# Two merges that end with their sums of squares, and a post-norm, a pre-norm and router logits in one block

## The chip, the cores and the metric

The kernel runs on one core of a Trainium2 chip. The metric is the device time of one execution in microseconds (us), the median of several runs. PE is TensorE, DVE VectorE, ACT ScalarE, POOL GpSimd, and SP the engine that issues the DMAs here.

## The reference

Two transformer blocks one after the other, over 256 tokens of 1024 features, all in float32. The parts around the change:

```python
# first block
mix_lat = (sigmoid(p11) * (y_a @ w_pa) + sigmoid(p12) * (y_b @ w_pb)) @ w_out
x  = x + g1 * mix_lat
h2 = rms_norm(x, norm2_g) * (1.0 + sc2) + sh2
x  = x + g2 * hier_moe(h2, ...)            # 32 experts
x  = rms_norm(x, final_norm_g)             # also modulated into the second block's input
# second block
mix_x = (g[:, :, 0] * f_branch + g[:, :, 1] * s_branch) @ w_out
hx = hx + g1 * rms_norm_2(mix_x, norm_mix_post)
h  = rms_norm_2(hx, norm_ffn_pre) * (1 + sc2) + sh2
aff = softmax(h @ w_router)                # 16 experts, each chooses 32 tokens
hx = hx + g2 * rms_norm_2(expert_choice_ffn(h, aff, ...), norm_ffn_post)
```

`rms_norm(x, g)` is `x * rsqrt(mean(x * x) + eps) * g`, the mean over the features of a token.

## The kernel before

Activations are kept with features on the partitions: `xT` is 8 tiles of 128 features x 256 tokens (KT = 8, SEQ = 256). A sum over features is therefore made on PE, as a product of a matrix of ones with the squares. PE multiplies float32 in two passes, so the trace has two records for a matmul of 256 columns.

The program is a row of stages with a barrier of all engines between them, and most stages are several blocks, each with an instruction list per engine and a border at its end. Engines meet through counting semaphores (`wait_ge`, `then_inc`). All large weights are read from HBM by DMAs on SP's queue; a ring of three slots of 2 MB each serves the stages up to the experts, and `ring.send` issues a block when the slot's `used` semaphore says that PE has drained its products. Within an expert stage the ring's slots become part of a larger set (8 in moe1, 9 in moe2), and SP issues a block's load whenever its slot was used up.

The stages in question, in their order:

- **merge1**, ending with `merge_out("merge1b", ...)`: 24 products of 256 tokens. The first 16 are the two branches, gated and added by DVE into `y`; the last 8 are `y @ w_out`, and DVE adds each, times a gain, to `xT` (line 1434).
- **router1**: `norm_modulate` calls `rms`, which squares on ACT (line 501), sums on PE (line 511), makes the mean on DVE (line 521), the root on ACT (line 503) and the reciprocal on DVE (line 523). DVE then scales (line 1457) and ACT shifts (line 1469). In the same block SP loads the second context (line 1501) and small tables, PE turns the context (line 1512) and ACT copies it out (line 1518), ahead of its shifts. The next block makes the router's logits (line 1543).
- **moe1**: 32 experts of the first block; SP's loads begin at line 1689.
- The second block's mixer, ending with **merge2**: the same `merge_out`, whose last 8 results DVE copies to `mix` (line 1436). Then `add_normed` runs `rms` over `mix`, and DVE scales (line 2503) and adds to `xT` (line 2506), all in a block of its own.
- **route2**: `rms` over `xT`, scaling and shift as above; beside it SP loads the router table (line 2544), a table of indices, and the blocks 3 to 8 of the experts (line 2548).
- **moe2**: logits with the tokens' columns stationary (line 2696), 16 transposes of h (line 2702), softmax on DVE and ACT (from line 2815), the affinities turned (line 2706), rows of affinities spread over the partitions (line 2613, in `row`), DVE's counts and selection (lines 2782 to 2791), zeroing of the accumulators (line 2714), the first expert's tokens gathered (line 2718). Then `gate(0)` is the first product with an expert's weights (line 2623); its drain frees the first slot, for which SP waits at line 2608.

## Time and profile before

| | us |
|---|---|
| median of 3 runs (2403.92 to 2410.29) | 2407.6 |
| the profiled execution | 2402.69 |
| its span in the profile | 2400.9 |
| PE busy | 2085.4 (87%) |
| DVE busy | 810.2 (34%) |
| ACT busy | 358.3 (15%) |
| POOL busy | 136.4 (6%) |
| mean DMA rate | 235 GB/s |

The profile is one execution, taken by the hardware profiler; times in it count from the span's start. Busy shares are averages over stages that differ much, so the stages around the change are read by themselves. PEclk is the granted TensorE clock, 1.00 for 2.4 GHz and 0.50 for 1.2 GHz. A matmul's record is one pass. "Idle before" is the time that an engine waited ahead of an instruction, and the arrow names what ended the wait.

### The profile page before, as it was taken

Reading aid. Unit: us, or ns where it says so; the run is one execution under the profiler, and the core shown is the slowest. Engines: PE = TensorE matmul, PEld = TensorE weight load, DVE = VectorE, ACT = ScalarE, POOL = GpSimd, SP = SyncE. Lnnn points to the kernel's source line nnn. Section 1 sums busy time; section 2 is a strip of 40 time slices with the busy share of each in tenths; the row PEclk is TensorE's granted clock in tenths of the full one; section 3 lists DMA queues with packets and bytes.
Section 4 is the critical chain, followed back from the end, with each engine's and each line's share of the span. In section 5 each row is a group of like instructions: output and inputs, shape, how many; then the busy total and the mean of one; then the engine's idle time right before and its main releaser. Section 6 shows DMA issues by size and latency. Waiting matters only on the chain. (4 is left out here: it accounts for less than half of the span.)

```text
span 2400.9 us, 26942 instructions
## 1 busy us (share of the span) xinstructions
PE 2085.4 (87%) x11064; PEld 1376.7 (57%) x11064; DVE 810.2 (34%) x1720; ACT 358.3 (15%) x599; POOL 136.4 (6%) x201
## 2 busy tenths in 40 slices
PE   6988998995899979888888799779999699888875
PEld 3477467642688865545455485547888555444433
DVE  4267157376744131111111224574111321111102
ACT  1122023001210031111111211102110211000001
POOL 0004004100100000000000100022000000000000
PEclk9999999986999989999999999889999799988987
DMA  8240250222077339999999922101424689999993
GB/s 318 105 176 1 92 201 1 84 102 106 15 284 262 140 100 430 430 429 432 429 432 428 396 90 70 70 1 47 140 88 160 276 339 428 428 429 428 428 429 159
DMA packets 112076, 564.16 MB, mean 235 GB/s; under 512 B 11037, under 2 KB 17889, under 8 KB 86885
## 3 DMA queue, kind: packets, MB, share of 16 engines
q1 hardware_dynamic: 111566, 562.56, 58.0%
q8 instruction: 77, 1.26, 0.2%
q14 instruction: 26, 0.21, 0.0%
q10 hardware_dynamic: 407, 0.13, 0.0%
HBM read 561.62 MB, written 1.05 MB: 234 GB/s over the span
## 5 line engine op out<-in xcount | busy, mean ns | idle before, releaser
L652 PE MATMUL ps<-arena 128*128 128x256 f32 (+1 forms) x2560 | 694.7, 432 | 29.4 <-PEq L336 15.4
L652 PEld LDWEIGHTS ps<-arena 128*128 128x128 f32 x2560 | 487.8, 192 | 227.2 <-issue 168.3
L2623 PE MATMUL ps<-arena 128*32 128x512 f32 x1024 | 140.3, 670 | 38.0 <-DMA arena<-in_w_e_up 33.8
L1953 PE MATMUL ps<-arena 128*128 128x256 f32 (+1 forms) x448 | 130.3, 452 | 5.9 <-DMA arena<-in_w_in 4.3
L1740 PE MATMUL ps<-arena 128*32 128x512 f32 x1024 | 123.6, 599 | 9.1 <-issue 9.0
L1782 PE MATMUL ps<-arena 128*128 128x256 f32 x512 | 127.6, 405 | 0.7 <-ACT arena L1830 0.7
L592 DVE SCALAR_TENSOR_TENSOR arena<-arena 128x512 f32<-128x512 f32 x168 | 123.8, 751 | 4.6
L1953 PEld LDWEIGHTS ps<-arena 128*128 128x128 f32 x448 | 86.6, 195 | 48.7 <-issue 34.1
L1782 PEld LDWEIGHTS ps<-arena 128*128 128x128 f32 x512 | 101.2, 203 | 16.1 <-ACT arena L1830 1.6
L2623 PEld LDWEIGHTS ps<-arena 128*32 128x32 f32 x1024 | 29.8, 117 | 126.2 <-issue 88.7
L1773 PE MATMUL ps<-arena 128*32 128x512 f32 x512 | 68.2, 603 | 32.3 <-ACT arena L1830 22.7
L2679 PE MATMUL ps<-arena 128*32 128x512 f32 x512 | 67.9, 639 | 21.1 <-DMA arena<-in_w_e_down 14.2
L1740 PEld LDWEIGHTS ps<-arena 128*32 128x32 f32 x1024 | 29.1, 109 | 80.1 <-issue 80.1
L2689 PE MATMUL ps<-arena 128*128 128x256 f32 x256 | 72.8, 448 | 0.7 <-ACT arena L2748 0.7
L2689 PEld LDWEIGHTS ps<-arena 128*128 128x128 f32 x256 | 57.1, 229 | 11.4 <-ACT arena L2748 1.6
L957 POOL TENSOR_TENSOR arena<-arena 128x128 f32<-128x128 f32 x112 | 57.9, 550 | 80.4 <-ACT arena L941 80.4
L1879 DVE TENSOR_TENSOR arena<-arena,ps 128x128 f32<-128x128 f32 x32 | 9.3, 290 | 157.0 <-ACT arena L1825 157.0
L1773 PEld LDWEIGHTS ps<-arena 128*32 128x32 f32 x512 | 10.9, 108 | 89.0 <-ACT arena L1830 51.7
L1830 ACT ACTIVATE arena<-ps 128x512 f32<-128x512 f32 x64 | 38.2, 597 | 132.3 <-PE ps L1773 132.3
L2679 PEld LDWEIGHTS ps<-arena 128*32 128x32 f32 x512 | 14.1, 112 | 74.4 <-issue 52.6
L1877 DVE COPY arena<-ps 128x512 f32<-128x512 f32 x32 | 22.2, 694 | 96.0 <-PE ps L1740 96.0
L1760 PEld LDWEIGHTS ps<-arena 128*128 128x128 f32 x256 | 31.0, 191 | 37.3 <-issue 37.3
(422 smaller groups left out, 2396.2 us busy)
## 6 DMA issues: line engine op xcount, KB each, us to landing
arena<-in_w_gate SPq DMA_DIRECT2D x34, 2048.0 KB, 25.5
arena<-in_w_in SPq DMA_DIRECT2D x33, 2048.0 KB, 7.8
arena<-in_w_up SPq DMA_DIRECT2D x33, 2048.0 KB, 27.0
arena<-in_w_down SPq DMA_DIRECT2D x32, 2048.0 KB, 23.4
arena<-in_w_e_gate SPq DMA_DIRECT2D x32, 2048.0 KB, 28.2
arena<-in_w_e_up SPq DMA_DIRECT2D x32, 2048.0 KB, 25.1
arena<-in_w_e_down SPq DMA_DIRECT2D x32, 2048.0 KB, 33.4
arena<-in_w_ada SPq DMA_DIRECT2D x12, 2048.0 KB, 9.1
```

The lines of the kernel that those rows point to most:

```text
L592: ins = dve.scalar_tensor_tensor(acc, w[:, k, :], c, acc, ALU.mult, ALU.add)
L652: ins = pe.matmul(self.ps[:, n % NBANK, 0:cols], lhsT(w, k), rhs(w, k), start=k == 0, stop=k == kt - 1)
L957: ins = pool.tensor_tensor(XK[i % 2][:, lev, :].rearrange("p (n two m) -> p n two m", two=2, m=m), by_half(G[i % 2][:, 0, lev, :], 0, (LEV ...
L1740: ins = pe.matmul(ps[q * CAP:(q + 1) * CAP, bank, :], x[:, 2 * q + i, :], mat(b, w)[:, 2 * q + i, :], start=i == 0, stop=i == 1, skip_grou ...
L1760: pe.matmul(ps[:, 2, f * CAP:(f + 1) * CAP], gq[:, f * P:(f + 1) * P], stack, start=True, stop=True)
L1773: ins = pe.matmul(ps[q * CAP:(q + 1) * CAP, 3, :], aT[:, q, :], mat(b, "down")[:, q, h * 512:(h + 1) * 512], start=True, stop=True, skip_g ...
L1782: ins = pe.matmul(acc(o), yq[:, o, :], selT[e % 2], start=False, stop=e == last, skip_group_check=True)
L1830: act.activation(yq[:, 4 * h:4 * h + 4, :], ps[:, 3, :].rearrange("p (o c) -> p o c", c=P), ACT.Copy).then_inc(dkept, 1)
L1953: ins = pe.matmul(ps[:, n % NBANK, 0:TOK if kind == "b" else SEQ], w[:, k, t % 4 * P:(t % 4 + 1) * P], cols[kind](k), start=k == 0, stop=k ...
L2623: ins = pe.matmul(ps[q * CAP:(q + 1) * CAP, n, :], xe[e // pair % 2][:, 4 * h + q, e % pair * CAP:(e % pair + 1) * CAP], mat(b)[:, q, n * ...
L2679: ins = pe.matmul(ps[q * CAP:(q + 1) * CAP, 3, :], aT[:, 4 * h + q, :], mat(b)[:, q, n * 512:(n + 1) * 512], start=h == 0, stop=h == 1, sk ...
L2689: ins = pe.matmul(acc(o), yq[:, o, :], selT[e % 2], start=False, stop=e == last, skip_group_check=True)
```

## The change

It does four things.

- `merge_out` now squares each of its last 8 results on ACT as soon as DVE has stored it, and PE adds the squares up among its own products: the matmul for tile t - 3 follows tile t. After the last tile the same block makes the mean, the root and the reciprocal. ACT's square root is called once at the block's head on a single column.
- router1's norm block takes this reciprocal (`ready`) and no longer calls `rms`: DVE scales, ACT copies and shifts, PE turns the context, SP loads. SP's list in it is as before.
- After merge2, the post-norm's scaling, the addition to `xT`, the pre-norm and the logits are one block in route2. DVE scales, GpSimd adds, ACT squares, PE sums, and then mean, root, reciprocal, scaling, shift. The logits are made tile by tile with the router's 16 columns stationary and h moving (8 matmuls of 256 columns), and ACT copies them out. SP's load of block 8 waits until the additions and the sum are done, since its slot holds `mix` and the squares.
- moe2 turns the 16 x 256 logits by two transposes, and turns h in two halves, with the affinities' transposes in between.

```diff
--- before.py
+++ after.py
@@ -1399,14 +1399,18 @@
         y = A.take(KT, SEQ)
         t2 = [A.take(SEQ) for _ in range(2)]
         tiles = [(lambda w, k, j=j: w[:, k, j * P:(j + 1) * P], lambda w, k, b=b: yT[b][:, k, :], SEQ, KT) for b in range(2) for j in range(4)]
-        self.merge_out("merge1b", [tiles[0:4]] * 2 + [tiles[4:8]] * 2, gates[2:4], y, t2, self.ends["experts1"],
+        C = Arena(self.arena_t, self.A.end - 2 * KT * CTX - CTX - 232, self.A.end)
+        self.norm2_rstd, norm2_sq, warm = C.take(SEQ), C.take(KT, SEQ), C.take(1)
+        self.merge_out("merge1b", [tiles[0:4]] * 2 + [tiles[4:8]] * 2, gates[2:4], y, t2, self.ends["experts1"], norm2_sq, self.norm2_rstd, warm,
                        gain=self.mod1[:, 16:24, 0])
 
-    def merge_out(self, name, branch_tiles, gates, y, t2, end, gain=None, store=None):
...
+        squared, summed, meaned, rooted = S("squared"), S("summed"), S("meaned"), S("rooted")
+        result = self.xT if store is None else store
...
+                def add_square(k):
+                    pe.wait_ge(squared, k + 1)
+                    ins = pe.matmul(ps[:, 6, 0:SEQ], self.ones, sq[:, k, :], start=k == 0, stop=k == KT - 1)
+                    if k == KT - 1:
+                        ins.then_inc(summed, 1)
                 n = self.products(pe, branch_tiles, made, freed)
                 pe.wait_ge(ydone, KT)
-                self.products(pe, [tiles(y)] * 2, made, freed, first=n)
+                for t in range(KT):
+                    if t % 4 == 0:
+                        w, used = ring.take(pe)
+                    pe.wait_ge(freed, n + t - NBANK + 1)
+                    for k in range(KT):
+                        ins = pe.matmul(ps[:, (n + t) % NBANK, 0:SEQ], w[:, k, t % 4 * P:(t % 4 + 1) * P], y[:, k, :],
+                                        start=k == 0, stop=k == KT - 1)
+                    ins.then_inc(made, 1)
+                    if t % 4 == 3:
+                        pe.drain().then_inc(used, 1)
+                    if t >= 3:
+                        add_square(t - 3)
+                for k in range(KT - 3, KT):
+                    add_square(k)
+
+            @block.scalar
+            def _(act):
+
+                act.activation(warm, self.ones[:, 0:1], ACT.Sqrt)
+                for k in range(KT):
+                    act.wait_ge(freed, 2 * KT + k + 1)
+                    act.activation(sq[:, k, :], result[:, k, :], ACT.Square).then_inc(squared, 1)
+                act.wait_ge(meaned, 1)
+                act.activation(rstd, rstd, ACT.Sqrt).then_inc(rooted, 1)
 
...
+                if before:
+                    before(dve)
...
+                dve.wait_ge(summed, 1)
+                dve.tensor_scalar(rstd, ps[:, 6, 0:SEQ], 1.0 / D, EPS, ALU.mult, ALU.add).then_inc(meaned, 1)
+                dve.wait_ge(rooted, 1)
+                dve.reciprocal(rstd, rstd)
 
     def norm_modulate(self, name, src, dst, gain_col, scale, shift, A, pe_after=None, dve_after=None, act_each=None,
-                       beside=None, act_before=None):
-
-        rstd, sq, g = A.take(SEQ), A.take(KT, SEQ), A.take(KT)
+                       beside=None, act_before=None, ready=None):
+
+        g = A.take(KT)
...
-        self.rms(name, src, KT, SEQ, rstd, sq, before=gains, after=scaling, act_after=shifting if shift is not None or act_each else None,
-                 pe_after=pe_after, beside=beside)
+        rstd = ready
+        with self.nc.Block() as block:
...
+            @block.tensor
+            def _(pe):
+                pe_after(pe)
+
+            @block.scalar
+            def _(act):
+                shifting(act)
+
+            @block.vector
+            def _(dve):
+                gains(dve)
+                scaling(dve)
 
 
...
+                           pe_after=turn_context, beside=loads, act_before=keep_context, ready=self.norm2_rstd)
...
+        y, t2 = A.take(KT, SEQ), [A.take(SEQ) for _ in range(2)]
+
...
+        self.more_slots = [B.take(4096) for _ in range(6)]
+        self.mix_rstd, self.mix_gain, self.ffn_gain, warm = B.take(SEQ), B.take(KT), B.take(KT), B.take(1)
+        C = Arena(self.arena_t, self.A.end - 4096 - 288, self.A.end)
+        self.mix, self.mix_sq = C.take(KT, SEQ), C.take(KT, SEQ)
...
+
+        def gains(dve):
+            dve.tensor_tensor(self.mix_gain, self.P_("mix_post"), self.mod2[:, 16:24, 0], ALU.mult)
+            dve.scalar_tensor_tensor(self.ffn_gain, self.mod2[:, 32:40, 0], 1.0, self.P_("ffn_pre"), ALU.add, ALU.mult)
...
+                       self.ends["experts2"], self.mix_sq, self.mix_rstd, warm, store=self.mix, before=gains)
...
+        with nc.Block() as block:
...
+                sp.dma_start(self.wr2, d["w_router_2"].rearrange("(k p) n -> p k n", p=P)).then_inc(loaded, 16)
+                sp.dma_start(self.iota2, d["k_iota"][:, 0:CAP]).then_inc(loaded, 16)
+                for b in range(3, 9):
+                    if b == 8:
+                        sp.wait_ge(added, KT)
+                        sp.wait_ge(summed, 1)
+                    t, e = self.expert_block(b)
+                    sp.dma_start(self.more_slots[b - 3].rearrange("p (k c) -> p k c", c=D), src[t][e]).then_inc(self.loaded_at[b], 16)
+
             @block.gpsimd
             def _(pool):
+                for k in range(KT):
+                    pool.wait_ge(scaled, k + 1)
+                    pool.tensor_tensor(x[:, k, :], x[:, k, :], mix[:, k, :], ALU.add).then_inc(added, 1)
...
 
-            @block.sync
-            def _(sp):
-                sp.dma_start(self.wr2, d["w_router_2"].rearrange("(k p) n -> p k n", p=P)).then_inc(loaded, 16)
-                sp.dma_start(self.iota2, d["k_iota"][:, 0:CAP]).then_inc(loaded, 16)
-                for b in range(3, 9):
-                    t, e = self.expert_block(b)
-                    sp.dma_start(self.more_slots[b - 3].rearrange("p (k c) -> p k c", c=D), src[t][e]).then_inc(self.loaded_at[b], 16)
-        self.norm_modulate("ffn_pre", self.xT, self.h2, self.P_("ffn_pre"), self.mod2[:, 32:40, 0], self.mod2[:, 24:32, 0],
-                           norm_area, beside=beside)
...
+            def _(act):
+                for k in range(KT):
+                    act.wait_ge(added, k + 1)
+                    act.activation(sq[:, k, :], x[:, k, :], ACT.Square).then_inc(squared, 1)
+                act.wait_ge(meaned, 1)
+                act.activation(rstd, rstd, ACT.Sqrt).then_inc(rooted, 1)
+                for k in range(KT):
+                    act.wait_ge(normed, k + 1)
+                    act.activation(h2[:, k, :], h2[:, k, :], ACT.Identity, bias=self.mod2[:, 24 + k, 0:1]).then_inc(shifted, 1)
+                act.wait_ge(lmade, 1)
+                act.activation(self.logitsT[0:E2, :], self.ps[0:E2, 1, 0:SEQ], ACT.Copy)
+
+            @block.tensor
+            def _(pe):
+                for k in range(KT):
+                    pe.wait_ge(squared, k + 1)
+                    ins = pe.matmul(self.ps[:, 0, 0:SEQ], self.ones, sq[:, k, :], start=k == 0, stop=k == KT - 1)
+                ins.then_inc(summed, 1)
+                pe.wait_ge(loaded, 32)
+                for k in range(KT):
+                    pe.wait_ge(shifted, k + 1)
+                    ins = pe.matmul(self.ps[0:E2, 1, 0:SEQ], self.wr2[:, k, :], h2[:, k, :], start=k == 0, stop=k == KT - 1)
+                ins.then_inc(lmade, 1)
...
+            @block.vector
+            def _(dve):
+                for k in range(KT):
+                    dve.scalar_tensor_tensor(mix[:, k, :], mix[:, k, :], self.mix_gain[:, k:k + 1], rstd, ALU.mult, ALU.mult
+                                             ).then_inc(scaled, 1)
+                dve.wait_ge(summed, 1)
+                dve.tensor_scalar(rstd, self.ps[:, 0, 0:SEQ], 1.0 / D, EPS, ALU.mult, ALU.add).then_inc(meaned, 1)
+                dve.wait_ge(rooted, 1)
+                dve.reciprocal(rstd, rstd).then_inc(inverted, 1)
+                dve.wait_ge(inverted, 1)
+                for k in range(KT):
+                    dve.scalar_tensor_tensor(h2[:, k, :], x[:, k, :], self.ffn_gain[:, k:k + 1], rstd, ALU.mult, ALU.mult
+                                             ).then_inc(normed, 1)
...
-                pe.wait_ge(self.loaded2, 32)
+                def turn_h(ks):
+                    for k in ks:
+                        if k >= 4:
+                            pe.wait_ge(hkept, k - 3)
+                        for c in range(2):
+                            ins = pe.transpose(ps[:, 4 + k % 4, c * P:(c + 1) * P], self.h2[:, k, c * P:(c + 1) * P], self.ident)
+                        ins.then_inc(hturned, 1)
                 for c in range(2):
-                    for k in range(KT):
-                        ins = pe.matmul(ps[:, c, 0:E2], self.h2[:, k, c * P:(c + 1) * P], self.wr2[:, k, :], start=k == 0, stop=k == KT - 1)
+                    ins = pe.transpose(ps[:, c, 0:E2], self.logitsT[0:E2, c * P:(c + 1) * P], self.ident[0:E2, 0:E2])
...
+                turn_h(range(4))
                 pe.wait_ge(amade, 1)
                 for c in range(2):
                     ins = pe.transpose(ps[0:E2, 2, c * P:(c + 1) * P], aff[:, c, :], self.ident)
                 ins.then_inc(aturned, 1)
+                turn_h(range(4, KT))
                 pe.wait_ge(akept, 1)
                 for r in range(4):
                     row(r, ps[:, 3 - r // 2, r % 2 * SEQ:(r % 2 + 1) * SEQ])
```

## Rows read from the trace of the kernel before

**Rows 1.** windows, moe1 and moe2: us, busy PE/PEld/DVE/ACT/POOL, PEclk, DMA share, GB/s

```profile
1000.00:1010.00 10.00, 9.43 (x71) 5.93 (x74) 2.00 (x6) 0.88 (x2) 0.00 (x0) 1.00 1.02 433
...
2200.00:2210.00 10.00, 6.38 (x57) 2.47 (x59) 2.31 (x4) 0.00 (x0) 0.00 (x0) 1.00 1.00 426
```

**Rows 2.** timeline, merge1b to moe1: start, us, engine, line, operation, [idle before <-releaser]

```profile
845.44 14.05 PE L652 MATMUL ps<-arena 128*128 128x256 f32 x64 [0.26 <-issue]
...
859.53 0.48 DVE L1434 SCALAR_TENSOR_TENSOR arena<-ps,arena 128x256 f32<-128x256 f32 x1 [2.97 <-PE ps L652]
...
860.76 0.88 SPq L1501 DMA_DIRECT2D arena<-in_ctx  x2
...
865.03 0.42 DVE L521 TENSOR_SCALAR arena<-ps 128x256 f32<-128x256 f32 x1 [4.05 <-PE ps L511]
...
865.94 1.75 DVE L523 RECIPROCAL arena<-arena 128x256 f32<-128x256 f32 x1 [0.48 <-ACT arena L503]
...
869.89 3.37 PE L1512 MATMUL ps<-arena 128*128 128x128 f32 x16 [4.89 <-DMA arena<-in_ctx]
...
873.78 3.29 ACT L1469 ACTIVATE arena<-arena 128x256 f32<-128x256 f32 x8
...
877.36 7.01 PE L1543 MATMUL ps<-arena 128*128 128x36 f32 x32 [4.11 <-PEq L494]
...
897.30 0.33 SPq L1689 DMA_DIRECT2D arena<-in_w_up  x1
```

**Rows 3.** DMA issues of 840 to 900 us, then of 0 to 40 us: count, KB, us to landing

```profile
arena<-in_ctx SPq DMA_DIRECT2D x2, 512.0 KB, 8.1
...
arena<-in_ctx SPq DMA_DIRECT2D x2, 512.0 KB, 4.4
```

**Rows 4.** timeline, the end of merge2 to moe2's first freed slot

```profile
1873.90 0.42 DVE L1436 COPY arena<-ps 128x256 f32<-128x256 f32 x1 [3.03 <-PE ps L652]
...
1878.92 0.42 DVE L521 TENSOR_SCALAR arena<-ps 128x256 f32<-128x256 f32 x1 [4.04 <-PE ps L511]
...
1881.61 3.25 DVE L2503 SCALAR_TENSOR_TENSOR arena<-arena 128x256 f32<-128x256 f32 x8
...
1888.26 0.38 SPq L2544 DMA_DIRECT2D arena<-in_w_router  x1
...
1888.75 6.42 PE L511 MATMUL ps<-arena 128*128 128x256 f32 x16 [9.87 <-ACT arena L501]
...
1909.27 3.65 PE L2702 MATMUL ps<-arena 128*128 128x128 f32 x16
...
1909.47 0.19 DVE L2815 TENSOR_REDUCE arena<-ps 128x2 f32<-128x32 f32 x1 [6.39 <-PE ps L2696]
...
1913.86 3.78 PE L2613 MATMUL ps<-arena 16*128 16x256 f32 x8 [0.50 <-DVE arena L2822]
...
1917.56 5.67 PE L2714 MATMUL ps<-arena 128*128 128x512 f32 x8
...
1919.79 0.29 DVE L2791 TENSOR_TENSOR arena<-arena 128x128 f32<-128x128 f32 x1
...
1927.44 3.96 PE L2623 MATMUL ps<-arena 128*32 128x512 f32 x32 [0.69 <-ACT arena L2762]
...
1929.44 0.33 SPq L2608 DMA_DIRECT2D arena<-in_w_e_up  x1
```

**Rows 5.** GpSimd's products by line: ns min/median/max, first and last start, shape

```profile
L1536 POOL TENSOR_TENSOR arena<-arena x8: 615/615/617, 877.4 to 881.4; 128x256 f32<-128x256 f32 x8
...
L2313 POOL TENSOR_TENSOR arena<-short_numbers,arena x32: 825/1015/2337, 1578.9 to 1647.6; 128x384 f32<-128x384 f32 x32
```

**Rows 6.** timeline, VectorE in ssd: two products without GpSimd, then two beside it

```profile
1599.98 1.02 DVE L2354 TENSOR_TENSOR arena<-arena 128x384 f32<-128x384 f32 x2
...
1605.28 1.86 DVE L2354 TENSOR_TENSOR arena<-arena 128x384 f32<-128x384 f32 x2 [2.85 <-ACT arena L2322]
```

**Rows 7.** window of 1 us of TensorE: us, PE busy (x), PEclk, DMA share, GB/s

```profile
1902.00:1903.00 1.00, 0.55 (x3) 0.50 0.92 393
```

27 lines of the change are left out of this document (12 added, 15 removed).

## The prediction

> **What bounds the kernel now.** I read the page's slices first and then the stages one by one in tables of windows. The two expert stages, moe1 (about 897 to 1368 us) and moe2 (about 1927 to 2378), take some 920 of the 2400.9 us, and in both the DMA engines are busy all the time at about 430 GB/s [rows 1]. A block of weights is 2048 KB, so it takes 2.097 MB / 0.429 MB per us = 4.89 us. Such a stage ends when its stream of blocks ends, and the stream begins at a fixed event: in moe1 with SP's first load at the head of the stage (897.30, [rows 2]), in moe2 when the first product with an expert's weights, gate(0), frees a slot (1929.44, [rows 4]). So whatever brings these two events forward brings the end forward by the same time, and whatever delays them delays it. The change lies right ahead of each. There I read the timeline in order of time: from the end of merge1b through router1's norm [rows 2], and from the end of merge2 through both norms and the logits to gate(0) [rows 4]. In both stretches the engines wait for each other in turn; nothing is full, so the work here is a chain of latencies, summed below.
>
> **Part 1: the sum of squares inside the merge.** Before, eight squares, eight ones-matmuls, the mean, the root and the reciprocal come after a block border. After, the matmul for tile t-3 is put behind tile t, so four of the eight lie ahead of the last tile and four behind it. PE is dense there (64 records in 14.05 us [rows 2], two records per matmul, so 0.44 us per matmul), so these four delay the last tile by 4 x 0.44 = 1.76 us. They cannot stall PE on a square: DVE's step and ACT's square take under 1 us together and have three tiles' time. Behind the last tile come the 0.26 us that PE needs at a weight block's border [rows 2], and four more matmuls, 1.76 us; the last square is ready before its turn. The mean, which started at 865.03, 5.50 us after DVE's last step at 859.53, starts at 859.53 + 1.76 + 0.26 + 1.76 + 0.05 = 863.36: 1.7 us earlier. The same in merge2: 1873.90 + 3.83 = 1877.7 against 1878.92, 1.2 us earlier [rows 4]. The square root's table load lies under the products, where ACT waits; it lay under the matmuls before.
>
> **Part 2: router1, where the change costs.** From the mean to the end of the reciprocal it is 865.94 + 1.75 - 865.03 = 2.66 us [rows 2]. That now comes ahead of the block border, so the border is reached at 863.36 + 2.66 = 866.0, not 860.02. The border itself takes 0.74 us (860.02 to 860.76). Behind it stand SP's loads of the second context: first issue at 866.75 instead of 860.76, 6.0 us later. And this load is what the stage waits for now: PE begins to turn the context at 869.89, having waited for it, ACT's copies follow, then ACT's eight shifts, and these end at 873.78 + 3.29 = 877.07, after which the logits start at 877.36 [rows 2]. DVE's scaling was long done, so the reciprocal that comes early helps nobody. How long does the later load take? Before, it stood behind a 2 MB block of the ring and took 8.1 us; at the start of the kernel, in an empty queue, the same size took 4.4 us [rows 3]. The ring's last block is issued about 861.3 and over at about 868, when the context's data would begin. I take 4.4: 866.75 + 0.44 (second issue) + 4.4 + 0.1 = 871.7, **1.8 us later** than 869.89. Ends: 1.0, if it lands a little quicker, and 6.0, if it takes as long as before. Behind it nothing changes, so moe1's first load and its whole stream move by +1.8.
>
> **Part 3: merge2 to the logits.** Reciprocal done at 1877.7 + 2.66 = 1880.4, border 0.73, so route2 begins at 1881.1 instead of 1888.26: 7.2 us earlier, because eight scalings and eight additions have moved behind it. SP's loads of six expert blocks move with it (the last one now waits for the additions and the sum; five blocks of 4.89 us are queued ahead of it, so nobody waits for that).
> Then DVE scales (3.25 / 8 = 0.41 us each [rows 4]) while GpSimd adds (0.615 us each when alone [rows 5]). Do they overlap? In ssd, two DVE products of two SBUF operands took 1.02 us with GpSimd idle and 1.86 us beside GpSimd's two [rows 6]: nearly no overlap. One after the other they take 3.25 + 8 x 0.62 = 8.2 us, until 1889.3; with full overlap the last addition ends at 1881.1 + 0.5 + 4.96 = 1886.6. I take 1889.2. By the Trainium skill's page "SBUF — State Buffer", section "SBUF: two separate sides", a DVE instruction with two SBUF inputs and a reading GpSimd instruction hold a common port pair in turn, and the loser blocks wholly. That speaks against this pairing; by it the stretch takes the full 8.2 us, and without it 5.5.
> The square's matmul starts some 0.5 us after its operand (1888.26 to 1888.75 [rows 4]) and takes 0.5 to 0.8: sums at 1890.4, reciprocal done at 1893.1. The first scaled, shifted tile reaches PE after 0.41 + 0.41 + 0.1, at 1894.0. **Here the clock decides.** With the router's columns stationary there are eight matmuls over 256 columns instead of sixteen over 16. In the trace of before, PE is granted 1.2 GHz at this place [rows 7], after having idled, and sixteen records of that size took 6.42 us there, 0.80 per matmul [rows 4]. At 0.80 the logits end at 1900.4, at 0.44 at 1897.5. Add ACT's copy (0.45, by its shifts' 0.41), the border (0.73) and two small transposes (0.6, by the 0.23 of one transpose in [rows 4] and a handover): DVE's first maximum at 1902.2 or 1899.3 instead of 1909.47, that is -7.3 or -10.2. Both ends stay for the range. I take 1 us of the 2.9, as the row of before is the nearest and the logits are denser than what ran there: -8.3.
>
> **Part 4: moe2's head.** Before, the row matmuls started 4.39 us after the first maximum (1913.86), and PE had sixteen transposes of h in between, 3.65 us [rows 4], with the affinities' own two behind them. Now the affinities' stand between the two halves. That saves between nothing and half the sixteen (1.8); I take 0.6, since the second half still stands ahead of the rows. From there to gate(0) it is 13.6 us. Its longest piece is four row matmuls and eight zeroing records on PE, the latter 5.67 us at 0.71 us each from 1917.56 [rows 4]. At the full clock they would not be the last, and DVE's selection would be, done at 1919.79 + 0.29 = 1920.1, against the end of the zeroing at 1917.56 + 5.67 = 1923.2: 3.1 us less. Since dense matmuls and transposes now follow one another closely, I take half of it, 1.5. Sum of parts 3 and 4: -8.3 - 0.6 - 1.5 = -10.4, and I keep **-10.7**, between it and the -13.1 that the overlap of DVE and GpSimd would give, and near the first. The six blocks, 29.3 us from about 1883, have landed by 1912.5, before gate(0) frees the first slot at 1929.44 - 10.7 = 1918.7, so the stream is not held by them.
>
> **Sum.** +1.8 - 10.7 = -8.9, so the profiled execution, 2402.69 us (span 2400.9), would take 2393.8. It lies 4.9 below the median of the runs, 2407.6, which gives 2398.7: **2398.5**.
>
> **The rivals.**
> *The clock stays up and the engines overlap.* +1.8 - 10.2 - 0.6 - 3.1 = -12.1, and with the overlap of part 3 another 2.7: -14.8. From the median, 2395.5 to 2392.8. For it: PE is dense until 1877.7, and idles under 5 us before the sums. Against it: 1.2 GHz in all this stretch before [rows 7].
> *The clock stays down, or the context lands late.* All at 1.2 GHz: +1.8 - 7.3 - 0.6 = -6.1, 2401.5. A context that takes 8 us again: 6.0 - 10.7 = -4.7, 2402.9. Either is within 0.3% of before.
> *GpSimd becomes the bound.* The longest GpSimd product in ssd, beside DVE, took 2.34 us [rows 5]. If each of the eight additions took that, the stretch would be 18.7 us instead of 8.2: -8.9 + 10.5 = +1.6, **2409.2, slower**. It decides from 8.9 / 8 = 1.1 us more per addition on, so from 2.1 us. Against it: those were 384 columns beside long DVE instructions; here it is 256 beside 0.41 us ones.
>
> **How the numbers follow.** Forecast 0.53, fast rival 0.16, slow clock or late context 0.25, GpSimd as bound 0.06. The range, 2391.5 to 2404, holds the forecast with its ends and most of both neighbours. Against 0.3% (7.2 us, about what a measurement of this kernel can tell from no change; the bound is 2400.4): faster 0.53 + 0.16 = 0.69; same 0.25 + 0.03; slower 0.03, the half of the last rival in which an addition takes 3 us.
>
> **What would show it.** In the changed kernel: the mean of merge2 2.1 us after DVE's last copy (5.0 before); the context's turn about 1.8 us later than before and moe1's first load with it; GpSimd's additions about 1 us apart; 0.8 or 0.44 us per logits matmul; from merge2's last copy to the first freed slot 1918.7 - 1875.7 = 43 us (55.5 before); moe1's and moe2's streams at the same rate as before. It is wrong if a stream does not follow its first event, if the context's load lands at another time than 4 to 5 us after its issue, or if PE's clock in the new chain is not a mix of the two levels.

## The result, and the profile after

| | us |
|---|---|
| before, median of 5 runs (2402.4 to 2410.29) | 2403.92 |
| after, median of 5 runs (2391.4 to 2393.97) | 2392.91 |
| ratio, 95% interval | 0.9948 [0.9935, 0.9960] |
| profiled execution after (its span) | 2391.9 (2390.1) |
| PE / DVE / ACT / POOL busy in it | 2090.6 / 809.2 / 361.4 / 141.7 |

The changed kernel is 11.0 us faster by the medians, 0.46%; the ratio of the runs, 0.9948, makes it 0.52%. The forecast was 2398.5: faster, but 5.6 us too high in its level. The engines are busy for as long as before, within 6 us; what is new lies in the two stretches ahead of moe1 and moe2.

**Ahead of moe1.** Timeline of the changed kernel, merge1b to moe1's first load (start, us, engine, line, operation, idle before and releaser), answering to [rows 2]:

```profile
863.56 0.48 DVE L1466 SCALAR_TENSOR_TENSOR arena<-ps,arena 128x256 f32<-128x256 f32 x1 [3.40 <-PE ps L1433]
...
865.66 0.42 DVE L1474 TENSOR_SCALAR arena<-ps 128x256 f32<-128x256 f32 x1 [1.62 <-PE ps L1423]
...
866.57 1.75 DVE L1476 RECIPROCAL arena<-arena 128x256 f32<-128x256 f32 x1 [0.48 <-ACT arena L1451]
...
869.08 0.80 SPq L1551 DMA_DIRECT2D arena<-in_ctx  x2
...
874.69 3.42 PE L1562 MATMUL ps<-arena 128*128 128x128 f32 x16 [9.07 <-DMA arena<-in_ctx]
...
878.64 3.29 ACT L1505 ACTIVATE arena<-arena 128x256 f32<-128x256 f32 x8
...
882.22 7.01 PE L1593 MATMUL ps<-arena 128*128 128x36 f32 x32 [4.11 <-PEq L1507]
...
902.53 0.33 SPq L1739 DMA_DIRECT2D arena<-in_w_up  x1
```

The mean comes 2.1 us after DVE's last step (5.5 before), and the reciprocal is done at 868.3, ahead of the border. It helps nobody: PE stands idle for 9.07 us until the context is there, whose load is issued only behind the border, at 869.08, and is usable 5.6 us later. ACT's shifts, the logits and moe1's first load follow at the distances of before, within 0.4 us.

**Ahead of moe2.** Timeline of the changed kernel, merge2's last copy to the first freed slot, answering to [rows 4]:

```profile
1876.87 0.43 DVE L1468 COPY arena<-ps 128x256 f32<-128x256 f32 x1 [3.46 <-PE ps L1433]
...
1878.97 0.42 DVE L1474 TENSOR_SCALAR arena<-ps 128x256 f32<-128x256 f32 x1 [1.68 <-PE ps L1423]
...
1882.36 5.55 DVE L2647 SCALAR_TENSOR_TENSOR arena<-arena 128x256 f32<-128x256 f32 x8 [0.73 <-PEq L336]
...
1882.93 6.07 POOL L2611 TENSOR_TENSOR arena<-arena 128x256 f32<-128x256 f32 x8 [232.86 <-DVE arena L2647]
...
1890.24 0.42 DVE L2650 TENSOR_SCALAR arena<-ps 128x256 f32<-128x256 f32 x1 [2.32 <-PE ps L2636]
...
1894.11 5.30 PE L2641 MATMUL ps<-arena 128*16 128x256 f32 x16 [3.91 <-ACT arena L2628]
...
1901.11 0.13 DVE L2922 TENSOR_REDUCE arena<-ps 128x2 f32<-128x32 f32 x1
...
1904.28 2.99 PE L2719 MATMUL ps<-arena 16*128 16x256 f32 x8
...
1907.20 6.04 PE L2821 MATMUL ps<-arena 128*128 128x512 f32 x8
...
1909.43 0.29 DVE L2898 TENSOR_TENSOR arena<-arena 128x128 f32<-128x128 f32 x1
...
1913.08 3.68 PE L2825 MATMUL ps<-arena 128*128 128x64 f32 x32
...
1919.45 0.33 SPq L2714 DMA_DIRECT2D arena<-in_w_e_up  x1
```

From the last copy (line 1468) to the first freed slot (line 2714) it is 42.6 us, 55.5 before. DVE's eight scalings took 5.55 us (3.25 alone, [rows 4]) beside GpSimd's eight additions, which took 6.07, 0.76 each (0.58 alone by the same measure: eight in 4.61 us at line 1536 of the kernel before; the 0.615 of [rows 5] is the length of one record, and records overlap). The zeroing (line 2821) is no faster than before, 6.04 us against 5.67, so the gather (line 2825) waits for it until 1913.08, although DVE's selection was ready at 1909.7.

**Where the 11 us are.** I cut each profile at four places of the code: the start of DVE's last addition into `y` in each merge (line 1440 before, 1472 after), moe1's first load, and the first freed slot in moe2. What lies outside the two stretches is the same code in both kernels.

| profile | merge1b to moe1 | merge2 to freed slot | all the rest |
|---|---|---|---|
| before | 66.68 | 84.45 | 2249.8 |
| after | 69.48 | 73.09 | 2247.5 |
| difference | +2.80 | -11.36 | -2.3 |

The two stretches give -8.56 of the profiled -10.8. The rest is 2.3 us shorter without a change of its code. It is a sum of larger pieces: +2.4 us up to merge1b's last addition, +2.5 in moe1 (to the sum of squares behind it), -6.4 in the mixer, -0.8 behind the freed slot. The eleven later profiles, below, have it between 2245.6 and 2254.4, so one profile's whole span can't resolve a few us, while the stretches repeat within 0.6 us where their code is the same.

### The profile page after: what moved, and what is told of

It reads as the page before. It is cut to its first block and busy times, and to the rows that moved or that the text cites. A ratio compares the mean times of both kernels' runs of the same rounds, so it can differ in the third digit from the quotient of the medians.

```text
span 2390.1 us, 26905 instructions
## 1 busy us (share of the span) xinstructions
PE 2090.6 (87%) x11050; PEld 1379.9 (58%) x11050; DVE 809.1 (34%) x1712; ACT 361.4 (15%) x602; POOL 141.7 (6%) x209
## 5 line engine op out<-in xcount | busy, mean ns | idle before, releaser
L652 PE MATMUL ps<-arena 128*128 128x256 f32 (+1 forms) x2304 | 637.8, 438 | 27.0 <-PEq L336 15.3
L652 PEld LDWEIGHTS ps<-arena 128*128 128x128 f32 x2304 | 439.9, 192 | 216.0 <-issue 165.7
L2003 PE MATMUL ps<-arena 128*128 128x256 f32 (+1 forms) x448 | 127.5, 445 | 3.4 <-DMA arena<-in_w_in 1.8
L1832 PE MATMUL ps<-arena 128*128 128x256 f32 x512 | 128.6, 407 | 0.7 <-ACT arena L1880 0.7
L1832 PEld LDWEIGHTS ps<-arena 128*128 128x128 f32 x512 | 102.2, 205 | 16.3 <-ACT arena L1880 1.6
L2003 PEld LDWEIGHTS ps<-arena 128*128 128x128 f32 x448 | 85.1, 191 | 44.8 <-issue 33.3
L2729 PEld LDWEIGHTS ps<-arena 128*32 128x32 f32 x1024 | 29.4, 116 | 123.3 <-issue 86.5
L2795 PE MATMUL ps<-arena 128*128 128x256 f32 x256 | 82.0, 491 | 0.7 <-ACT arena L2855 0.7
L1790 PEld LDWEIGHTS ps<-arena 128*32 128x32 f32 x1024 | 29.3, 110 | 81.0 <-issue 81.0
L2795 PEld LDWEIGHTS ps<-arena 128*128 128x128 f32 x256 | 63.6, 254 | 14.2 <-ACT arena L2855 1.6
L1823 PEld LDWEIGHTS ps<-arena 128*32 128x32 f32 x512 | 10.9, 108 | 88.7 <-ACT arena L1880 51.7
L1433 PE MATMUL ps<-arena 128*128 128x256 f32 x256 | 57.1, 380 | 2.0 <-DVE arena L1472 2.0
L1433 PEld LDWEIGHTS ps<-arena 128*128 128x128 f32 x256 | 48.4, 190 | 9.3 <-DVE arena L1472 2.8
```

Of the source, the lines that this page charges most:

```text
L652: ins = pe.matmul(self.ps[:, n % NBANK, 0:cols], lhsT(w, k), rhs(w, k), start=k == 0, stop=k == kt - 1)
L1433: ins = pe.matmul(ps[:, (n + t) % NBANK, 0:SEQ], w[:, k, t % 4 * P:(t % 4 + 1) * P], y[:, k, :], start=k == 0, stop=k == KT - 1)
L1790: ins = pe.matmul(ps[q * CAP:(q + 1) * CAP, bank, :], x[:, 2 * q + i, :], mat(b, w)[:, 2 * q + i, :], start=i == 0, stop=i == 1, skip_grou ...
L1823: ins = pe.matmul(ps[q * CAP:(q + 1) * CAP, 3, :], aT[:, q, :], mat(b, "down")[:, q, h * 512:(h + 1) * 512], start=True, stop=True, skip_g ...
L1832: ins = pe.matmul(acc(o), yq[:, o, :], selT[e % 2], start=False, stop=e == last, skip_group_check=True)
L2003: ins = pe.matmul(ps[:, n % NBANK, 0:TOK if kind == "b" else SEQ], w[:, k, t % 4 * P:(t % 4 + 1) * P], cols[kind](k), start=k == 0, stop=k ...
```

## The experiments

Each was timed in five rounds against the kernel before on the same chip. The stretches are read from the profile of each.

| kernel | median | before there | ratio [95%] | to moe1 | to freed slot | rest |
|---|---|---|---|---|---|---|
| e1_router1_only | 2405.91 | 2404.08 | 1.0009 [0.9999, 1.0018] | 69.60 | 83.93 | 2249.5 |
| e2_route2_only | 2391.65 | 2404.08 | 0.9949 [0.9930, 0.9969] | 67.14 | 73.09 | 2249.7 |
| e3_context_early | 2385.03 | 2404.08 | 0.9921 [0.9907, 0.9936] | 62.19 | 73.10 | 2252.9 |
| e4_clock_kept | 2392.32 | 2404.08 | 0.9949 [0.9931, 0.9966] | 69.50 | 69.83 | 2254.4 |
| e5_additions_on_dve | 2395.14 | 2405.73 | 0.9952 [0.9933, 0.9971] | 69.52 | 72.71 | 2251.3 |
| e6_tokens_stationary | 2395.64 | 2405.73 | 0.9965 [0.9954, 0.9976] | 69.54 | 73.91 | 2248.1 |
| e7_before_context_early | 2396.65 | 2405.73 | 0.9964 [0.9951, 0.9977] | 61.16 | 84.46 | 2253.2 |
| e8_early_and_clock | 2386.15 | 2405.73 | 0.9920 [0.9904, 0.9935] | 62.24 | 69.83 | 2253.2 |
| e9_fill_before_rows | 2381.63 | 2404.94 | 0.9899 [0.9884, 0.9914] | 62.24 | 69.66 | 2252.0 |
| e10_route2_and_context | 2383.31 | 2404.94 | 0.9908 [0.9895, 0.9922] | 61.08 | 73.10 | 2245.6 |
| e11_all_parts | 2378.28 | 2404.30 | 0.9890 [0.9873, 0.9906] | 61.08 | 69.76 | 2247.7 |

**The two halves, one at a time.** e1 takes the new merge and norm for merge1b and router1 alone, and merge2 as before; e2 the reverse. In e1, against the kernel before:

```diff
-        self.merge_out("merge1b", ..., gain=self.mod1[:, 16:24, 0])
+        self.merge_summed("merge1b", ..., norm2_sq, self.norm2_rstd, warm, gain=self.mod1[:, 16:24, 0])
-        self.norm_modulate("norm2", ..., act_before=keep_context)
+        self.norm_ready("norm2", ..., act_before=keep_context, ready=self.norm2_rstd)
```

> Only the first half of the change: merge1b sums its squares and router1's norm takes the finished reciprocal; merge2, route2 and moe2 stay as before. Theory A (the later load of the second context costs what the profile of the changed kernel shows locally, and moe1 hands it on): from DVE's last step of the branches in merge1b to moe1's first load 2.8 us longer than before (69.9 instead of 67.1), span and time +2 to +3 us against before, unless dips of the granted clock in unchanged stages hide it. Theory B (moe1 or the mixer behind it absorbs a late start, since the profile after lost 3.9 us again between moe1's first load and merge2): locally also +2.8, but the time equals before within 1 us.

In e2, against the changed kernel:

```diff
-        self.merge_out("merge1b", ..., norm2_sq, self.norm2_rstd, warm, gain=self.mod1[:, 16:24, 0])
+        self.merge_plain("merge1b", ..., gain=self.mod1[:, 16:24, 0])
-        rstd = ready
+        self.rms(name, src, KT, SEQ, rstd, sq, before=gains, after=scaling, act_after=shifting ...)
```

> Only the second half: merge2 sums its squares, one block with GpSimd's additions and the column-stationary logits, the new order in moe2; merge1b and router1 as before. Theory A: first result of merge2's last group to the first freed slot 11.4 us shorter than before, and the time 11 to 13 us under before, so 2 to 3 us under the changed kernel. Theory B: 11 us under before, the same as the changed kernel.

The first half alone costs 2.9 us in its stretch, and the time of the kernel is at best unchanged (the interval begins at 0.9999). The second half alone is as fast as the whole change, and its stretch is the same 73.09. So the whole gain is the second half's. Whether the delay ahead of moe1 is handed on (theory A), these times can't tell: e1's 1.8 us more lie between the two theories, and e2 is 1.3 us, not 2 to 3, under the changed kernel. The profiles say more. From moe1's first load to the sum of squares behind moe1 it is 475.6 us in the changed kernel and 475.5 in e1, 473.0 before: moe1 is no shorter for a late start. And on average the five kernels with the late load (the changed one, e1 and, below, e4 to e6) start moe1 at 903.2 and reach merge2's last addition into `y` at 1849.0 us, the six below with the context early (e3, e7 to e11) at 895.7 and 1842.0. So 7.0 of 7.5 us arrive, though single profiles lie up to 4.4 us off these averages.

**Does the late context cost it?** e3 is the changed kernel with the second context loaded at the head of the block that ends merge1, into a buffer of its own.

```diff
             @block.sync
             def _(sp):
+                if first:
+                    first(sp)
                 ring.send(sp, end)
...
-                for i in range(2):
-                    sp.dma_start(xin[:, i, :], d["ctx_2"][0, i * P:(i + 1) * P, :]).then_inc(xl, 16)
```

> The changed kernel with the two loads of the second context issued at the head of merge1b's last block, into a place of their own, instead of behind its border. Theory A (in router1 the context's load is what ends last): TensorE turns the context at the head of the norm block, ACT's shifts end some 7 us after that head instead of 12.8, the logits start 5 to 5.5 us sooner, the stretch to moe1's first load is about 2.5 us shorter than before (64.5 instead of 67.1), and the time is 5 us under the changed kernel. Rival (the small tables behind it on SP's queue end nearly as late): the logits move by 3 us or less.

The stretch was 7.3 us shorter than in the changed kernel, where 5.4 were expected (69.9 to 64.5, counted from 0.46 us earlier than here), and the ratio fell from 0.9948 to 0.9921, some 6.5 us. Timeline of e3 from merge1b's last result to the logits:

```profile
865.35 0.48 DVE L1475 SCALAR_TENSOR_TENSOR arena<-ps,arena 128x256 f32<-128x256 f32 x1 [3.40 <-PE ps L1442]
...
868.36 1.75 DVE L1485 RECIPROCAL arena<-arena 128x256 f32<-128x256 f32 x1 [0.48 <-ACT arena L1460]
...
870.92 1.94 PE L1569 MATMUL ps<-arena 128*128 128x128 f32 x16 [3.50 <-PEq L336]
...
873.50 3.30 ACT L1514 ACTIVATE arena<-arena 128x256 f32<-128x256 f32 x8
...
877.10 7.01 PE L1600 MATMUL ps<-arena 128*128 128x36 f32 x32 [4.24 <-PEq L1516]
```

PE turns the context as soon as the block begins, and in 1.94 us instead of 3.42.

**Was it late before, too?** e7 is the kernel before with that one edit; its norm squares in router1 as ever.

```diff
-        self.merge_out("merge1b", ..., gain=self.mod1[:, 16:24, 0])
+        self.merge_out("merge1b", ..., gain=self.mod1[:, 16:24, 0], first=context)
```

> The kernel before, with one edit: the second context is loaded at the head of the block that ends merge1, into a buffer of its own, and no longer at the head of router1's norm. The norm's squares stay in router1. Read over the stretch from DVE's last branch addition of merge1 to moe1's first load (66.68 us before, 69.48 changed, 62.19 in the changed kernel with the context early). Theory A: what sets this stretch is when the context lands, in all three; the squares among merge1's products add next to nothing, so this kernel takes 61.5 to 62.5 us there, some 4.5 to 5 less than before, and the median falls by about 5 against the kernel before. Theory B: in the kernel before, the norm's own chain covers the context's load, and only the merged squares made it late; then this kernel stays at 66 to 67 us and at the time of before.

The stretch is 61.16 us, 5.5 less than before and 1 us less than in e3. Timeline of e7:

```profile
862.86 0.48 DVE L1443 SCALAR_TENSOR_TENSOR arena<-ps,arena 128x256 f32<-128x256 f32 x1 [2.97 <-PE ps L652]
...
868.16 1.91 PE L1519 MATMUL ps<-arena 128*128 128x128 f32 x16
...
869.27 1.75 DVE L523 RECIPROCAL arena<-arena 128x256 f32<-128x256 f32 x1 [0.49 <-ACT arena L503]
...
871.07 3.26 DVE L1466 SCALAR_TENSOR_TENSOR arena<-arena 128x256 f32<-128x256 f32 x8
...
871.59 3.30 ACT L1478 ACTIVATE arena<-arena 128x256 f32<-128x256 f32 x8 [0.40 <-DVE arena L1466]
...
875.18 6.16 PE L1550 MATMUL ps<-arena 128*128 128x36 f32 x28 [5.11 <-PEq L494]
```

Here PE turns the context while the norm's mean is made, and ACT's copies lie beside the reciprocal; the shifts start 0.5 us after the scaling. From merge1b's last step to the logits it is 12.3 us; in e3 it is 11.8 (865.35 to 877.10), but behind a last tile that four sums have delayed by 1.6. So the squares among merge1's products cost 1.0 us once the context is early, and 2.8 us when it isn't. What held this place in the kernel before was the context's load, not the norm. e10, below, repeats it: 61.08.

**What the second engine brings.** e5 puts the eight additions on DVE, each one tile behind its scaling.

```diff
-                    pool.wait_ge(scaled, k + 1)
-                    pool.tensor_tensor(x[:, k, :], x[:, k, :], mix[:, k, :], ALU.add).then_inc(added, 1)
...
+                    if k:
+                        dve.wait_ge(scaled, k)
+                        dve.tensor_tensor(x[:, k - 1, :], x[:, k - 1, :], mix[:, k - 1, :], ALU.add).then_inc(added, 1)
```

> The changed kernel with the eight additions after merge2 moved from GpSimd to DVE, each one tile behind its scaling. Read over the stretch from DVE's last branch addition of merge2 to the first freed slot in moe2 (73.09 us in the changed kernel). Theory A: two engines that share one path to SBUF give little; beside each other scales and additions took 6.6 us there, and on DVE alone they are 8 x (0.41 + 0.35) = 6.1 us, so the stretch is 0.3 to 0.8 us shorter (72.3 to 72.8). Theory B: GpSimd's share does relieve DVE, and one engine alone needs at least the 8.2 us of the prediction, so the stretch is 1.3 to 2 us longer (74.4 to 75.1). Either is below what the times of the runs can tell; the profile decides.

72.71 us: 0.4 less than with GpSimd, as theory A has it. Timeline of e5, one scaling and its neighbours, and the mean:

```profile
1890.09 0.42 DVE L2647 TENSOR_TENSOR arena<-arena 128x256 f32<-128x256 f32 x1
...
1890.43 0.48 DVE L2643 SCALAR_TENSOR_TENSOR arena<-arena 128x256 f32<-128x256 f32 x1
...
1890.83 0.42 DVE L2647 TENSOR_TENSOR arena<-arena 128x256 f32<-128x256 f32 x1
...
1893.70 0.42 DVE L2651 TENSOR_SCALAR arena<-ps 128x256 f32<-128x256 f32 x1 [1.39 <-PE ps L2632]
```

A pair takes 0.74 us on DVE alone (1890.09 to 1890.83) and 0.76 with GpSimd adding (6.07 / 8). The two engines together are no quicker than the one.

**The logits' form, and the clock.** e6 makes the logits as before, in moe2, with the tokens' columns stationary; the rest of the change stays.

```diff
-                ins = pe.matmul(self.ps[0:E2, 1, 0:SEQ], self.wr2[:, k, :], h2[:, k, :], start=k == 0, stop=k == KT - 1)
...
-                    ins = pe.transpose(ps[:, c, 0:E2], self.logitsT[0:E2, c * P:(c + 1) * P], self.ident[0:E2, 0:E2])
+                    for k in range(KT):
+                        ins = pe.matmul(ps[:, c, 0:E2], self.h2[:, k, c * P:(c + 1) * P], self.wr2[:, k, :], start=k == 0, stop=k == KT - 1)
```

> The changed kernel with the logits made as before, in moe2, sixteen matmuls of 16 columns with the tokens' columns stationary; all else of the change stays. Theory A: the router's columns as stationary side are worth the difference of the two paths from the start of the pre-norm's scaling to the first maximum, 11.6 us in the kernel before and 8.2 in the changed one, so the stretch from merge2's last branch addition to the first freed slot grows from 73.1 to about 76.5 us, and the median by about 3.4. Theory B: at the lower granted clock the wide matmuls save nothing, the gain of this half came from the missing blocks alone, and the stretch stays within 0.7 us of 73.1.

The stretch grew by 0.8 us only, close to theory B, but for another reason than it names. Timeline of e6 from the logits to the gather:

```profile
1898.28 6.98 PE L2802 MATMUL ps<-arena 128*128 128x16 f32 x32 [7.32 <-PEq L336]
...
1905.30 0.19 DVE L2917 TENSOR_REDUCE arena<-ps 128x2 f32<-128x32 f32 x1 [6.39 <-PE ps L2802]
...
1909.11 2.07 PE L2712 MATMUL ps<-arena 16*128 16x256 f32 x8
...
1911.11 3.70 PE L2816 MATMUL ps<-arena 128*128 128x512 f32 x8
...
1914.19 0.29 DVE L2893 TENSOR_TENSOR arena<-arena 128x128 f32<-128x128 f32 x1
...
1914.65 3.68 PE L2820 MATMUL ps<-arena 128*128 128x64 f32 x32
```

Counted from merge2's mean, the first maximum did come 3.4 us later than in the changed kernel (25.58 against 22.14), as theory A says. But then the rows took 2.07 us instead of 2.99 and the zeroing 3.70 instead of 6.04, so that 2.6 of the 3.4 came back. Windows of PE (us, busy and records, PEclk, DMA share, GB/s), first e6 at its logits, rows and zeroing:

```profile
1899.00:1905.00 6.00, 6.00 (x30) 0.50 1.00 429
1909.20:1911.00 1.80, 1.80 (x8) 0.97 0.94 401
1911.20:1914.50 3.30, 3.30 (x8) 1.00 0.97 412
```

and the changed kernel at its logits, behind them, at its rows, its zeroing and its gather:

```profile
1894.00:1899.00 5.00, 4.89 (x15) 0.66 0.99 426
1899.50:1900.50 1.00, 0.00 (x0) 1.00 1.08 459
1904.30:1907.00 2.70, 2.70 (x9) 0.65 1.01 431
1907.50:1911.50 4.00, 4.00 (x5) 0.50 1.03 438
1912.50:1916.00 3.50, 3.50 (x29) 1.00 0.55 229
```

In e6 the logits run at 1.2 GHz without a gap, and the clock rises at about 1909.3, as the rows begin. In the changed kernel it is 0.66 at the logits and 1.00 behind them; it falls at about 1905.1, within the rows, and rises again at about 1912.0, a microsecond ahead of the gather. So the low clock of the logits is not simply handed on to the zeroing. Nor do its dense records alone bring the clock up in e6: in the kernel before, the same 32 records and the transposes behind them kept PE busy from 1902.5 to 1913.3 at 0.50, and the rows and most of the zeroing still followed at 0.50, until about 1921.6. What the other form loses in the rows and the zeroing is shown by e6; why the clock falls there is not.

**Keeping the clock.** e4 is the changed kernel; it fills PE's idle places between merge2's last product and the logits with products whose result nothing reads: six at the end of merge2's block, the others in route2's.

```diff
                 for k in range(KT - 3, KT):
                     add_square(k)
+                if busy:
+                    busy(pe, 6)
...
+                self.busy(pe, 4)
                 for k in range(KT):
+                    if k:
+                        self.busy(pe, 1, P)
                     pe.wait_ge(squared, k + 1)
...
                 ins.then_inc(summed, 1)
+                self.busy(pe, 8)
```

> The changed kernel with extra products on TensorE into an unused bank while it would idle: six after merge2's sums, four at the head of route2's block, a short one before each of its sums, eight between the sums and the logits; nothing reads them. Theory (1.2 GHz is what stretches the logits and the zeroing): granted clock 1.00 through both, logits 3.5 us instead of 5.3, zeroing 3.5 instead of 6.0, first freed slot 3 to 5 us sooner, the time 3 to 5 us under the changed kernel. Rival (the logits are paced by ACT's shifts, the gathering by DVE's selection, and the clock does not matter): under 1.5 us, or a loss where the extra products delay a sum.

The stretch fell by 3.3 us. Timeline of e4, logits, rows, zeroing:

```profile
1901.26 3.61 PE L2651 MATMUL ps<-arena 128*16 128x256 f32 x16 [0.45 <-ACT arena L2634]
...
1909.76 1.99 PE L2729 MATMUL ps<-arena 16*128 16x256 f32 x8
...
1911.67 5.40 PE L2831 MATMUL ps<-arena 128*128 128x512 f32 x8
```

The logits took 3.61 us instead of 5.30 and the rows 1.99 instead of 2.99, yet the zeroing was slow again, 5.40 us. The median did not show the 3.3 us: the rest of that profile is the longest of all. Whether the added products lengthen the rest, one profile can't tell; it is 2253.2 us in e8, which has them, and 2252.9 in e3, which has not.

e8 joins the two edits of e3 and e4, with no other.

> The changed kernel with both earlier edits: the second context loaded early, and products that nothing reads on TensorE's idle places ahead of the logits after merge2. If the two stretches add up, they are 62.2 and 69.8 us, 7.3 and 3.3 less than in the changed kernel, and the median comes to 2385.0 - 3.3 = about 2382, the fastest of all. If the dummy products bring a dip of the granted clock elsewhere instead, the stretches are as short but the median stays at 2385 or above.

The stretches add up (62.24 and 69.83). The median, 2386.15, is not below e3's, taken on another chip with another kernel before (2405.73); by the ratios, 0.9920 and 0.9921, the step from e3 to e8 is not resolved. e9 fills the place ahead of the rows as well, with six more such products.

```diff
                 ins.then_inc(lmade, 1)
+                self.busy(pe, 4)
...
                 turn_h(range(4))
+                for i in range(2):
+                    pe.matmul(ps[:, 3, SEQ:2 * SEQ], self.ones, self.h2[:, i, :], start=True, stop=True, skip_group_check=True)
                 pe.wait_ge(amade, 1)
```

> The changed kernel with the second context loaded early and the dummy products ahead of the logits after merge2 (69.83 us from merge2's last branch addition to the first freed slot), and now also six dummy products, which nothing reads, between the logits and the affinities' transposes, where TensorE idles. With the tokens' columns stationary, 32 dense records stood there, and after them the rows took 2.07 us and the zeroing 3.70 us; in the kernels with the router's columns stationary the zeroing took 5.4 to 6.0. Theory A: the idle places between the logits and the rows lower the clock for the zeroing; filled, the zeroing takes 3.7 us, selection ends last instead, and the stretch is 67.3 to 68.3 us. Theory B: the rows themselves, with 16 of 128 rows at work, lower it; the zeroing stays at 5.4 us and the stretch at 69.5 to 70.

Timeline of e9, the filling, the first transposes, rows, zeroing, selection, gather:

```profile
1895.06 1.99 PE L2566 MATMUL ps<-arena 128*128 128x256 f32 x8
...
1897.81 0.27 PE L2826 MATMUL ps<-arena 16*128 16x16 f32 x2 [0.75 <-PEq L336]
...
1901.53 1.99 PE L2738 MATMUL ps<-arena 16*128 16x256 f32 x8
...
1903.45 3.70 PE L2842 MATMUL ps<-arena 128*128 128x512 f32 x8
...
1906.52 0.29 DVE L2919 TENSOR_TENSOR arena<-arena 128x128 f32<-128x128 f32 x1
...
1906.99 3.68 PE L2846 MATMUL ps<-arena 128*128 128x64 f32 x32
```

The zeroing takes 3.70 us and the gather follows the selection at once, so the rows do not lower the clock by themselves (theory B). But four of the products end the block only at 1897.05, and the border behind it starts that much later, so the stretch is 69.66, a gain of 0.2, where 1.5 to 2.5 were expected.

**The parts together.** e10 leaves router1's norm as before, keeps the half after merge2, and loads the context early; e11 adds e5, e4, and three filling products instead of six.

The line of e10 that differs from e2, and the one of e11 that differs from e9's filling:

```diff
-        self.merge_plain("merge1b", ..., gain=self.mod1[:, 16:24, 0])
+        self.merge_plain("merge1b", ..., gain=self.mod1[:, 16:24, 0], first=context)
...
-                self.busy(pe, 4)
+                self.busy(pe, 1)
```

> Only the half of the change after merge2, with router1's norm as in the kernel before, and the second context loaded early. If the squares among merge1's products bring nothing once the context is early, the stretch from merge1's last branch addition to moe1's first load is 61.2 us, as in the kernel before with the context early, against 62.2 with the squares merged; after merge2 it is 73.1, as in the changed kernel. Together 5.5 + 11.4 = 16.9 us less than in the kernel before, a ratio of about 0.993, the same as the changed kernel with the context early or a little better. If the merged squares are worth the 1.7 us that the prediction gives them, the first stretch is 63 us or more.

> The parts that the runs favoured, together: only the half of the change after merge2, router1's norm as in the kernel before, the second context loaded early, the eight additions on DVE, dummy products ahead of the logits, and three (not six) between the logits and the affinities' transposes. If the stretches add up: 61.1 us from merge1's last branch addition to moe1's first load; after merge2 69.8, less 0.4 for the additions, less 1 to 1.6 for the zeroing at the full clock when the filling no longer delays the block's end, so 67.8 to 68.5. Against the kernel before that is 5.6 + 16.2 = some 21.8 us, a ratio near 0.991. If the filling again costs at the border what it gains in the zeroing, the second stretch stays at 69.3 to 69.7.

e10 has 61.08 and 73.10 us, to 0.1 what the parts gave alone. e11 has 61.08 and 69.76: with one filling product at the border instead of four the block ends early, but the zeroing is back at 5.40 us, and the stretch is no better than e8's 69.83, although the additions are on DVE. This speaks against theory A of e9: between the logits and the rows PE has the same single idle place in e11 as in e9, 0.75 us at the border, and the zeroing still takes as long as in e4 and e8, where PE idles there twice (1.16 and 0.90 us). What sets the clock at this place stays open. e11 is the fastest of all: its ratio of 0.9890 against 0.9948 of the changed kernel is 14 us, of which the stretch ahead of moe1 gives 8.4. That the times fall by more than the stretches (26.0 us against 5.6 + 14.7 for e11, 9.1 against 5.5 for e7) is not explained by any row; the profiled execution of e7 was the slowest of its seven runs (2400.91, median 2396.65), so part of it is which execution was profiled.

## Why the prediction was right and wrong

**The level failed, not the sign.** The step that failed is "It lies 4.9 below the median of the runs, 2407.6, which gives 2398.7". That median was the middle of three runs that lay 6.4 us apart. Two more runs brought it to 2403.92, and the later groups of 17, 18, 9 and 7 runs had 2404.08, 2405.73, 2404.94 and 2404.30. So the base was some 2 to 4 us too high, and against 2403.92 the forecast of 2398.5 is a gain of 5.4 us, half of the 11.0 measured. The profiled execution, 2402.69, from which the sum was made, was nearer; its own end, 2393.8, is 0.9 above the median measured. The remaining 1.9 of the 5.6 us (11.0 gained against 9.1) are, as far as the profiles show, not in the two stretches, whose -8.56 is 0.3 from the -8.9 forecast, but in the rest of the program, which no edit touches (2.3 there), and one profile of each kernel can't tell these from the scatter of the rest.

**The sum came out near because its terms err against each other.** In moe2's stretch, counted from merge2's last copy (1875.7 in the forecast, 1876.87 measured):

| us after the last copy | forecast | measured |
|---|---|---|
| merge2's mean | 2.1 | 2.1 |
| last addition done | 13.5 | 12.1 |
| second reciprocal done | 17.4 | 16.0 |
| first maximum | 25.5 | 24.2 |
| rows start | 29.3 | 27.4 |
| first freed slot | 43.0 | 42.6 |

- **Part 1** held in both merges: the mean is 1.80 us sooner after the last branch step in merge1b (forecast 1.7) and 1.32 in merge2 (1.2), and the four sums delay the last tile by 1.6 (1.76).
- **Part 2** had the mechanism, with its size off: moe1's first load is 2.8 us later in its stretch, not 1.8, within its ends (1.0 and 6.0). The load was issued when reckoned (869.08, less the 2.43 us by which merge1b's last addition already came later, 833.05 against 830.62, is 866.65; forecast 866.75), but it took 5.6 us from there to the first turn instead of 4.9, and another 0.4 us came behind the logits, where 16 records (line 1603) took 4.76 us instead of 3.63. The 0.6 to 0.7 us too little are a misread row: the 4.4 of [rows 3] is the median of two loads, which landed 3.8 and 5.1 us after their issues, and PE waits for both. With 5.1 for the second the sum gives 2.5 us later; the turn came 2.4 later, and its two loads landed after 3.8 and 5.2 us. What the part did not see, though it had the row, is that a place which waits for a transfer gains 5.5 us from an earlier issue (e7), more than all that the squares can give there.
- **Part 3**, "nearly no overlap": the additions ended 6.6 us after the scaling began, not 8.2. A pair takes 0.76 us where one after the other it would take 0.41 + 0.58 = 0.99 (1.02 with the 0.615 that the prediction took). The Trainium skill's page "SBUF — State Buffer", section "SBUF: two separate sides", has the loser of the shared port pair block wholly. By an estimate from it these would be 8.2 us; the trace agrees that both engines slow down (0.69 us per scaling instead of 0.41), not that one stands still for the other's whole duration, and the measurement decides. The logits took 0.66 us per matmul, between the ends 0.44 and 0.80, as the granted 0.66 says.
- **Part 4**, "I take half of it, 1.5", failed: nothing of the zeroing's 3.1 us was gained (6.04 us against 5.67), since the clock was at 1.2 GHz until about 1912.0. e6 and e9 show that 3.70 us are to be had there. The step from the sum, -10.4, to the -10.7 that was kept has no row behind it. The rows came 3.2 us after the first maximum, not 3.8, which gave 0.6 back.
- **The form of the logits** has no price of its own in the sum; it stands in the -7.3 or -10.2. e6 shows that it is worth 3.4 us at the first maximum and 0.8 us in the end. By subtraction, some 10.5 of the 11.4 us of this half are left for the block borders that fell away, the squares, sums and mean of the merge, and the scalings and additions side by side, which were not measured apart.
- **The streams** followed their first events, as said: from the first freed slot to the end of the span it is 470.6 us, 471.5 before.

**The rivals.** GpSimd as the bound fell: an addition took 0.76 us, far from 2.1. That the context would land late failed: its loads landed as fast as at the start of the kernel, not after the 7.6 and 8.7 us of router1 before. That the clock would stay down held for most of the zeroing, but only for part of the logits. The fast rival's times, 2392.8 to 2395.5, hold the one measured, yet its conditions came only in part (some overlap, and no full clock at the logits and the zeroing): it stands on the same base of 2407.6, and from 2403.9 it would have been 2389 to 2392. What was held against it, "1.2 GHz in all this stretch before", rests on one window; in the trace of before the clock is 1.00 until 1884 and again from 1895 to 1897.

## What to carry to other kernels

Ask of each place what ends its wait before shortening the work there: ahead of moe1 a load of 1 MB issued behind the border was the bound before and after, and moving its issue brought 5.5 us where moving eight squares brought nothing. A form of a product that is quicker by itself can lose its gain in the next steps, here 2.6 of 3.4 us, so read the granted clock behind it too. When a wait is for several loads, take the last one's latency and not the median's. And take the base of a forecast of half a per cent from many runs, or from the profiled execution, not from the median of three.

## What the runs showed of the hardware that was not expected

**The same code at two clocks.** Places that no edit touches differ between profiles, this one by 1.7 us. The sum of squares behind moe1, 16 records on PE, in the kernel before and then in the changed one (timelines):

```profile
1370.33 3.72 PE L1977 MATMUL ps<-arena 128*128 128x256 f32 x16 [3.15 <-ACT arena L1996]
```

```profile
1378.09 5.41 PE L2027 MATMUL ps<-arena 128*128 128x256 f32 x16 [3.15 <-ACT arena L2046]
```

That such places make up the whole spread of the rest, 2245.6 to 2254.4 us, was not summed. In the 18 runs of the kernel before on one chip, the three at a mean granted clock of 0.927 to 0.929 took 2399.1 to 2402.94 us, the four at 0.922, 2405.69 to 2408.98.

**The work just ahead does not tell the clock.** In e6, 32 records of logits without a gap at 0.50 were followed by rows at 0.97 and zeroing at 1.00; in the kernel before the same records were followed by rows and zeroing at 0.50. In e9 and e11 the last 6.4 us ahead of the zeroing are the same, down to the idle place, and it took 3.70 us in one and 5.40 in the other.

**Two engines as fast as one.** Beside each other DVE's scalings went from 0.41 to 0.69 us and GpSimd's additions from 0.58 to 0.76; DVE alone does both in 0.74.
